# Mixer row tiles transposed by DMA instead of TensorE, with the norm vector folded into w_in on the chip

**Profile.** One profiled execution on the slowest core, in us unless ns is written; L12 is line 12 of the kernel. 1 busy time (PEld: TensorE's weight loads), 2 busy tenths in 40 slices (PEclk: granted clock), 3 DMA queues, 4 the chain that ended last, 5 costly groups with the idle time before them and its releaser, 6 DMA issues.

```text
span 1765.9 us, 30309 instructions; the slowest of 8 cores (1734.0 to 1765.9 us)
## 1 busy us (share of the span) xinstructions
PE 1613.7 (91%) x8528; PEld 771.6 (44%) x8528; DVE 1193.2 (68%) x2341; ACT 834.0 (47%) x1695; POOL 551.7 (31%) x812
## 2 busy tenths in 40 slices
PE   4679899987767899998999999999999999999997
PEld 2345455444423444444444444444444444444433
DVE  4466566664734566776887867787777786787764
ACT  3354255432333666664655454454444544544431
POOL 5666654445000000000343333333323333333320
PEclk9899999998889999999999999999999999999999
DMA  7577788856674598995763555645646555554412
GB/s 176 111 156 156 180 197 198 181 142 128 138 165 166 163 197 184 213 223 146 266 199 114 155 163 154 208 140 160 189 146 183 170 153 173 158 161 135 142 66 77
DMA packets 173926, 288.30 MB, mean 163 GB/s; under 512 B 112352, under 2 KB 114528, under 8 KB 172896
## 3 DMA queue, kind: packets, MB, share of 16 engines
q1 hardware_dynamic: 162624, 236.41, 45.4%
q0 software_dynamic: 5952, 31.07, 11.6%
q10 hardware_dynamic: 5184, 18.88, 3.8%
HBM read 241.86 MB, written 61.87 MB: 172 GB/s over the span
## 4 chain that ended last, share of the span: by engine, by line
PE 67%; DMA 10%; SPq 9%; DVE 5%; issue 4%; ACT 4%; DVEq 0%; ACTq 0%; POOLq 0%; POOL 0%
PE pmb L269 66%; SPq L1122 6%; DMA t<-t 4%; DMA x<-t 4%; SPq L1113 3%; DMA t<-x 2%; ACT t L516 2%; ACT t L471 1%; DVE t L804 1%; PE pmb L317 0%; DVE t L701 0%; DVE t L675 0%; PE ptb L388 0%; DVE t L677 0%; DVE t L673 0%
## 5 line engine op out<-in xcount | busy, mean ns | idle before, releaser
L269 PE MATMUL pmb<-t,t 128*128 128x512 bf16 x6816 | 1514.4, 384 | 84.5 <-DMA t<-t 47.5
L269 PEld LDWEIGHTS pmb<-t,t 128*128 128x128 bf16 x6816 | 669.5, 99 | 901.4 <-issue 134.7
L804 DVE SCALAR_TENSOR_TENSOR t<-pmb,t,t 128x511 f32<-128x511 f32 x352 | 262.0, 744 | 103.6 <-POOL t L1017 80.8
L548 ACT ACTIVATE t<-pmb,t 128x512 f32<-128x512 f32 x352 | 275.1, 785 | 77.1 <-PE pmb L269 77.0
L1025 POOL TENSOR_TENSOR t<-t 128x512 bf16<-128x512 f32 x176 | 231.4, 1315 | 200.2 <-ACT t L554 146.8
L807 DVE SCALAR_TENSOR_TENSOR t<-pmb,t,t 128x510 f32<-128x510 f32 x352 | 263.4, 748 | 38.5 <-DVE t L804 2.3
L471 ACT ACTIVATE t<-t 128x1024 bf16<-128x1024 f32 x132 | 139.6, 1058 | 216.3 <-DVE t L766 161.6
L766 DVE TENSOR_TENSOR t<-pmb,t 128x512 f32<-128x512 f32 x192 | 130.1, 687 | 153.2 <-PE pmb L269 153.2
L1017 POOL TENSOR_TENSOR t<-t,t 128x2 f32<-128x2 f32 x264 | 68.4, 259 | 439.7 <-ACT t L548 375.6
L554 ACT ACTIVATE t<-t 128x512 f32<-128x512 f32 x176 | 110.7, 629 | 73.6 <-DVE t L807 73.4
L547 ACT COPY t<-pmb 128x2 f32<-128x2 f32 x264 | 41.7, 158 | 171.9 <-PE pmb L269 171.6
(11 more groups left out here) (84 smaller groups left out, 948.0 us busy)
## 6 DMA issues: line engine op xcount, KB each, us to landing
t<-wub SPq DMA_DIRECT2D x176, 512.0 KB, 4.6
t<-x SPq DMA_DIRECT2D x128, 512.0 KB, 6.4
x<-t SPq DMA_DIRECT2D x64, 512.0 KB, 5.0
t<-x ACTq DMA_DIRECT2D x32, 512.0 KB, 7.8
out<-t SPq DMA_DIRECT2D x32, 512.0 KB, 5.6
wub<-w_up POOLq DMA_DIRECT2D x22, 512.0 KB, 7.7
t<-t SPq DMA_DIRECT2D x256, 32.0 KB, 4.7
t<-w_down POOLq DMA_DIRECT2D x11, 512.0 KB, 8.5
```

Of the source, the lines that this page charges most:

```text
L269: ins = e.matmul(out, lhsT=l, rhs=r, start=(i == 0), stop=(i == n - 1))
L548: e.activation(out=aGV[n % NA][:, xi, :], in_=bk[:], func=AF.Identity, scale=vcol(V_FW + ch * 3 + 2), bias=vcol(V_FB + ch)).then_inc(*fa.e ...
L804: e.scalar_tensor_tensor(out=a[:, 1:512], in0=bk[:, 0:511], scalar=vcol(V_FW + ch * 3 + 1), in1=a[:, 1:512], op0=ALU.mult, op1=ALU.add).th ...
```

**Timings so far.**

- time, median of 3 runs: 1775.86 us (1774.28 to 1780.36)
- the profiled execution's own time: 1767.41 us
- span of its slowest core: 1765.9 us (cores 1734.0 to 1765.9)
- PE busy: 1613.7 us, 91%
- VectorE busy: 1193.2 us, 68%
- ScalarE busy: 834.0 us, 47%
- GpSimd busy: 551.7 us, 31%

**Computes.**

```python
h = rmsnorm(x, norm_mix_g[l])            # (x * rsqrt(mean(x*x) + eps)) * g
u = h @ w_in[l]                          # 1536 columns
y_conv = conformer_conv_mixer(u[..., :1024], ...)   # val * sigmoid(gate), causal conv of 31, layernorm, silu
y_pool = pooling_mixer(u[..., 1024:], pool_w[l], pool_scale[l])
x = x + concatenate([y_conv, y_pool]) @ w_out[l]
# ... then cross-attention into mem, and a gated FFN with a causal conv of 3
```

**Patch.** From block 1 on, ScalarE issues a transposing DMA (`turn`) straight from `hb` into `hT` after each norm, and stage 1 waits for these transfers (`d_hm`) in place of the evictions (`te`). A later norm waits for the transfer that read its buffer of `hb`. The norms of a block stand two before and two behind the pool copies on ScalarE. Block 0 is still transposed on PE and evicted without the norm vector. VectorE multiplies the norm vector into `w_in` in place, in six pieces (`gain`), as they are loaded; stage 1 of block 0 waits for these (`gw`), and the tables of the convolution that VectorE builds in block 0 are set in a new order around them.

```diff
             def stage1(b):
-                e.wait_ge(*te.at(("mix", b * 4 + 3)))
+                if b == 0:
+                    e.wait_ge(*te.at(("mix", 3)))
+                else:
+                    for i in range(4):
+                        e.wait_ge(*d_hm[i].at(b * 4 + i))
...
                     if b == 0:
-                        e.wait_ge(*d_win[c].at(0))
+                        e.wait_ge(*gw.at(c))
...
-                    if b + 1 < NB:
-                        transposes("mix", (b + 1) * 4 + g)
...
+                    elif last[0] == "mix" and last[1] >= 4:
+                        e.wait_ge(*d_hm[last[1] % 4].at(last[1]))
...
+            def turn(t):
+
+                e.wait_ge(*hn.at(("mix", t)))
+                if t >= 8:
+                    e.wait_ge(*m_pool.at((t // 4 - 2, 3)))
+                e.dma_start_transpose(out=hT[:, t // 4 % 2, :, t % 4 * 128:(t % 4 + 1) * 128], in_=hb[:, t % 2, :]).then_inc(*d_hm[t % 4].ev(t, 16))
...
-                for g in range(4):
-                    if it + 1 < NB:
-                        normed("mix", (it + 1) * 4 + g, xin[:, g, :])
-                        load_next(it + 2, g)
-                    upool(it, g)
+                for g in range(8):
+                    if it + 1 < NB and g in (0, 1, 6, 7):
+                        i = g % 4
+                        normed("mix", (it + 1) * 4 + i, xin[:, i, :])
+                        turn((it + 1) * 4 + i)
+                        load_next(it + 2, i)
+                    if g in (2, 3, 4, 5):
+                        upool(it, g - 2)
...
+            def gain(i):
+
+                e.wait_ge(*d_win[i].at(0))
+                v = w_in[:, 2 * i:2 * i + 2]
+                e.tensor_tensor(out=v, in0=v, in1=vcol(V_GMIX, KD).unsqueeze(1).unsqueeze(3).to_broadcast([128, 2, KD, 128]), op=ALU.mult).then_inc(*gw.ev(i))
...
-                    evict("mix", i - 1, hT[:, 0, :, (i - 1) * 128:i * 128], V_GMIX)
-            evict("mix", 3, hT[:, 0, :, 384:512], V_GMIX)
+                    evict("mix", i - 1, hT[:, 0, :, (i - 1) * 128:i * 128], None)
+            gain(0)
+            evict("mix", 3, hT[:, 0, :, 384:512], None)
+            gain(1)
...
                     if it == 0:
-                        table(8 + 2 * c)
-                        table(9 + 2 * c)
+                        for i in ((2,), (3,), (4, 5), ())[c]:
+                            gain(i)
+                        for ct in ((8,), (9,), (), (10, 11, 12, 13, 14, 15))[c]:
+                            table(ct)
...
-                if it + 1 < NB:
-                    for i in range(4):
-                        evict("mix", (it + 1) * 4 + i, hT[:, (it + 1) % 2, :, i * 128:(i + 1) * 128], V_GMIX)
```

More of the change, by code:

```diff
@@ L201, in emit_program @@
         d_hT = [sig("d_hT%d" % i) for i in range(4)]
+        d_hm, gw = [sig("d_hm%d" % i) for i in range(4)], sig("gw")
         d_wub = [sig("d_wub%d" % i) for i in range(4)]
@@ L291, in stage1 @@
                     if b == 0 and g % 2 == 0:
-                        e.wait_ge(*d_win[4 + g // 2].at(0))
+                        e.wait_ge(*gw.at(4 + g // 2))
                     bk = bank(("pool", b, g), ucp, (b, g))
                     mms(bk[:], [(w_in[:, 8 + g, k, :], h[:, k, :]) for k in range(KD)]).then_inc(*m_pool.ev((b, g)))
-                    if b + 1 < NB:
-                        transposes("mix", (b + 1) * 4 + g)
             def poolproj(b):
@@ L477, in normed @@
                 if t % 2 in hblast:
-                    if hblast[t % 2][0] == "att":
-                        e.wait_ge(*d_hT[(t - 2) % 4].at(hblast[t % 2]))
+                    last = hblast[t % 2]
+                    if last[0] == "att":
+                        e.wait_ge(*d_hT[(t - 2) % 4].at(last))
+                    elif last[0] == "mix" and last[1] >= 4:
+                        e.wait_ge(*d_hm[last[1] % 4].at(last[1]))
                     else:
```

**Outcome.** Run time went up by 0.72%.

The changed kernel took 1785.19 us at the median against 1775.29 us for the kernel before in the same rounds; the ratio is 1.0072, 95% interval 1.0043 to 1.0101: slower, by less than 1%.

The account below looks back on a forecast made before the run. Steady mixer blocks were taken as bound by the loop in which the output projection waits for DMA-shuffled tiles. Terms of -5, +2 and about +1 us a block summed to +4 us: 1780 us, range 1760 to 1802.

Parts of the forecast that it names:

- side: Whole kernel: slower by over 0.3% had the highest chance, 0.43; within 0.3% had 0.30; faster by over 0.3% had 0.27.
- block 1 was to become some 5 us shorter: Mixer block 1: PE, in order, no longer stands behind the next block's norm and its pool matmuls; some 5 us saved.
- The landing: Mixer's 28 added transposing transfers: taken to land in 4.7 us after issue.
- The contention of 0 to 4 us a block in seven blocks: Mixer: transposing transfers meet the shuffles on DMA engines already 80% busy; later loads of next rows give some back.
- That the steady blocks gain nothing: Steady mixer blocks: transposes and evictions stand outside the loop, so PE only arrives earlier at the same output projection wait.
- the 40 us of transposes: PE in the mixer: 28 groups of eight transposes removed, 1.03 us of matmul each plus start gaps, put at 40 us.
- The issue was to cost ScalarE 5.4 us a block, off the loop: ScalarE in the mixer: issuing transposing transfers costs 5.4 us a block, behind the SiLU pieces and so mostly off the loop.
- The multiplication was put at 2.4 us each, 1 to 4 us in block 0: VectorE, block 0: six multiplications of w_in by the gain, about 2.4 us each, replace tables and dearer evictions; 1 to 4 us.
- 2 us lost in block 0: Block 0: the +2 us term of the sum, where the multiplications of w_in were put at 1 to 4 us.
- about 1 us a block was to be lost: Mixer blocks: the sum's term of about +1 us a block; contention was put at 0 to 4 us in seven blocks.

**Why the prediction was right in side and range and wrong in its parts.**

The prediction said 1780 us, 4 us more than before; measured were 0.72% more, 13 us (9.9 us between the medians). The main cause of the loss: the transposing transfers of blocks 1 and 2 land late, and TensorE has too little else to do there. It stood still 28.45 us ahead of stage 1 of block 1 and 25.94 us ahead of stage 1 of block 2. With those two blocks transposed on TensorE, in ScalarE's old order, and all else as changed, the time was 0.9961 of the kernel before (0.9921 to 1.0002), about 20 us below the changed kernel; with the norm vector's multiplication left out of both kernels, the same exchange was worth 28 us. Putting ScalarE's old order back alone made the kernel no faster (1.0168 of the time before), so the gain lies with the transposes.

**The step that failed: block 1 was to become some 5 us shorter.** It was reasoned that TensorE, freed of its transposes, no longer stands behind the next block's norm. It does not; but it then stands behind the transfer. Stage 1 of block 1 started at 92.86 us where it had started at 65.51, and the convolution behind it 18.4 us later than before. Once the pipeline is full, a convolution, an output projection and a pool projection lie on TensorE between a tile's norm and its use; in blocks 1 and 2 it is not yet full, and most of a transfer's landing shows.

**The landing was taken from another stage.** The prediction used 4.7 us, the median of the attention and FFN stages, and the mixer's own median, 6.3 us, is near it. The two that count took 17.09 and 39.76 us, while the start of this kernel also moves w_out, casts w_up and loads rows. With w_out and the casts moved back, TensorE's waits for transfers at the start fell from 38 to 55 us on the eight cores to 17 to 23 us: this traffic accounts for a large part of the lateness. The time gained only 0.5% by it, with overlapping intervals; that the same traffic then held up later blocks is likely, as these took 52.8 us each in place of 50.2, but was not tested.

**The contention of 0 to 4 us a block in seven blocks was mis-sized and in the wrong place.** The loss came in two blocks. ScalarE's queue rose from 3.8% to 7.0% of the 16 DMA engines' time. If its 36 loads of 512 KB took what they did (67.1 us, 1.86 us each), the 28 transfers of 256 KB took 57.5 us, 2.05 us each: an estimate of over twice a load's time per byte. The Trainium skill (Advanced Engine Details and Errata, X-Bar Transpose) says that transposing DMAs on this chip are as fast as regular ones; the numbers here differ, and they decide, though they were taken among other traffic and not of a transfer by itself. The Trainium skill (DMA: Bandwidth & Descriptors, Queues, rings and completion order) has each DMA engine take turns between queues packet by packet; that fits a transfer that lands late while other queues carry bulk data, but no run here shows the turns themselves.

**That the steady blocks gain nothing was not borne out.** The reasoning was that the loop runs from SiLU through the shuffles to the output projection, so that TensorE, freed of transposes, would only arrive earlier at the same wait; the 40 us of transposes were put too high besides: a group of eight took 0.61 us in the middle of block 1 in place of 1.03, and TensorE's busy time fell by 19.7 us. But two kernels that transpose blocks 0 to 2 alike, on TensorE, and differ only in the blocks behind, took 1772.00 to 1785.06 us with these transposed on TensorE and 1763.37 to 1771.36 us with DMA: 10 to 12 us gained. The changed kernel, too, was 31.1 us behind at block 1 and 18.4 us at block 7 (the start of a small matmul that each block does once, the mean of the eight cores of one execution), and so won back 12.7 us. Why stays open. DMA took the transposes and evictions off TensorE and VectorE, and ScalarE's order changed with it; with the old order put back a block took 51.7 us from block 2 to 6, as before the change, against 50.2 in the changed kernel. A kernel without the multiplication and with DMA from block 3 on took 51.4 us, so single executions do not settle it.

**The issue was to cost ScalarE 5.4 us a block, off the loop; that was right but for one case.** The median was 1308 ns; one issue in block 1 took 13.64 us (13.5 to 13.9 us on the eight cores), and every load behind it on ScalarE waited too. It makes up most of the 17.09 us that this transfer took to land, and so lies in TensorE's first wait.

**The multiplication was put at 2.4 us each, 1 to 4 us in block 0; that was too small, and mattered little.** The six took 2.56 to 3.94 us, and block 0's last gating product started at 62.35 us, 8.9 us later. Yet the kernel that multiplies w_in by the norm vector but transposes all blocks on TensorE took 1.0016 of the time before (0.9983 to 1.0049), and leaving the multiplications, and with them the norm vector, out of the changed kernel won nothing (1.0089 on another chip, against 1.0072): stage 1 of block 1 waits for transfers either way. With blocks 1 and 2 on TensorE it won 0.4%, of which the intervals leave open whether it is real.

That the forecast came out near was luck: two errors partly cancelled. At block 1 the kernel was 31.1 us behind, where the forecast had 5 us won in block 1 and 2 us lost in block 0; by block 7 it had won back 12.7 us, where about 1 us a block was to be lost.

**What to carry to other kernels.**

Before moving work from an engine to DMA, look at each block for what the engine does between the moment the transfer can start and the moment its data are needed: a landing that hides in the full pipeline was exposed here in the blocks that fill it. Take the landing time from the stretch where it will run, with that stretch's other traffic. A change of method can start at the first block in which it is hidden: here the same change from block 3 on turned a loss of 0.7% into 0.4% below the kernel before, which is not quite told from nothing (interval 0.9921 to 1.0002).

**What the runs showed of the hardware.**

A DMA issue is not of constant length: on ScalarE's queue it took 1239 ns at the least and 13.64 us at the most in the changed kernel, 20.39 us at the most with the old order on ScalarE. The long one of the changed kernel came at the same transfer on all eight cores, the fourth of block 1. With DMA engines 89% busy at 128 GB/s, a transposing transfer of 256 KB needed 39.76 us to land; the least in the same run was 2.9 us.
